# Layer 0 projects raw tokens, and root and shift follow at the banks; x and modulation loads alternate

**Profiler page.** How to read it: one execution, slowest core, us unless ns; L and a number is a source line. 1 busy time by engine, 2 the same in 40 slices (tenths; PEclk the granted TensorE clock), 3 DMA queues, 4 the chain that set the end, 5 groups by cost and what they waited for, 6 DMA issues and landing times.

```text
span 1192.1 us, 20219 instructions
## 1 busy us (share of the span) xinstructions
PE 1154.6 (97%) x8098; PEld 1096.8 (92%) x8098; DVE 619.4 (52%) x1419; ACT 443.0 (37%) x1004; POOL 366.9 (31%) x284
## 2 busy tenths in 40 slices
PE   3989999999999999999999999999999999999996
PEld 2789999989999999999999999998999999999995
DVE  5747876755764523252584355675344451334266
ACT  4433455444453111142353345554445311123231
POOL 0023231254352122223452332124334212223342
PEclk9999999999999999999999999999999999999998
DMA  9522222233310112234452110222121111222334
GB/s 353 209 71 96 75 97 86 91 103 100 132 46 25 35 49 89 94 106 144 154 184 75 40 63 22 92 84 70 63 75 33 36 36 36 101 81 81 124 111 159
DMA packets 42861, 110.80 MB, mean 93 GB/s; under 512 B 6032, under 2 KB 21520, under 8 KB 41488
## 3 DMA queue, kind: packets, MB, share of 16 engines
q1 hardware_dynamic: 38736, 105.58, 26.2%
q10 hardware_dynamic: 4032, 3.93, 0.9%
HBM read 99.27 MB, written 10.22 MB: 92 GB/s over the span
## 4 chain that ended last, share of the span: by engine, by line
PE 89%; DVE 2%; issue 0%; DVEq 0%; ACT 0%; ACTq 0%
PE psum L1114 71%; PE psum L1124 5%; PE psum L1143 5%; PE psum L1132 5%; PE psum L1151 1%; PE psum L1160 1%; PE psum L1261 0%; PE psum L1169 0%; DVE small L198 0%; DVE slots L1707 0%; DVE small L200 0%; DVE xy L1420 0%; PE psum L187 0%; DVE prob L1579 0%; PE psum L1177 0%
## 5 line engine op out<-in xcount | busy, mean ns | idle before, releaser
L288 POOL TENSOR_TENSOR w_lo<-w_raw,w_hi 128x512 fp32r<-128x512 f32 x144 | 203.7, 1434 | 639.7 <-ACT w_hi L282 633.3
L1114 PE MATMUL psum<-h_hi,w_hi 128*128 128x384 f32 x1680 | 350.7, 343 | 0.5 <-ACT w_hi L282 0.5
L1114 PE MATMUL psum<-h_lo,w_hi 128*128 128x384 f32 x1680 | 350.1, 340 | 0.0
L1114 PE MATMUL psum<-h_hi,w_lo 128*128 128x384 f32 x1680 | 326.8, 335 | 0.0
L1114 PEld LDWEIGHTS psum<-h_hi,w_hi 128*128 128x128 f32 x1680 | 286.7, 188 | 13.7 <-issue 9.4
L1114 PEld LDWEIGHTS psum<-h_hi,w_lo 128*128 128x128 f32 x1680 | 294.7, 188 | 0.0
L1114 PEld LDWEIGHTS psum<-h_lo,w_hi 128*128 128x128 f32 x1680 | 290.1, 188 | 4.1 <-issue 4.0
L282 ACT CAST w_hi<-w_raw 128x512 fp32r<-128x512 f32 x144 | 82.0, 618 | 164.0 <-PE psum L1114 145.1
L1007 ACT ACTIVATE prob<-prob,stat 128x512 f32<-128x512 f32 (+2 forms) x144 | 96.4, 671 | 85.8 <-DVE stat L1579 85.6
L1589 DVE TENSOR_SCALAR prob<-prob,stat 128x512 f32<-128x512 f32 (+1 forms) x144 | 82.4, 572 | 6.5
L1420 DVE SCALAR_TENSOR_TENSOR xy<-xy,silu 128x1024 f32<-128x1024 f32 x56 | 83.9, 1539 | 3.3 <-DMA xy<-in_w_mod 1.9
(11 more groups left out here) (119 smaller groups left out, 1078.1 us busy)
## 6 DMA issues: line engine op xcount, KB each, us to landing
w_raw<-in_w_tiles SPq DMA_DIRECT2D x72, 512.0 KB, 3.3
xy<-in_w_mod SPq DMA_DIRECT2D x32, 512.0 KB, 4.4
table<-in_rpb SPq DMA_DIRECT2D x48, 192.0 KB, 3.4
slots<-in_w_mod SPq DMA_DIRECT2D x8, 1024.0 KB, 6.3
table<-in_w_tiles SPq DMA_DIRECT2D x16, 512.0 KB, 3.5
xy<-in_xT SPq DMA_DIRECT2D x8, 576.0 KB, 7.2
slots<-in_xT SPq DMA_DIRECT2D x8, 384.0 KB, 4.8
x_kept<-xy SPq DMA_DIRECT2D x8, 384.0 KB, 5.3
```

The lines of the kernel that those rows point to most:

```text
L288: nc.gpsimd.tensor_tensor(w_lo[:, w % 2, a:b], RAW[raw_at(w)][:, a:b], w_hi[:, w % 2, a:b], ALU.subtract).then_inc(s.lo_ready, 1)
L1114: return nc.tensor.matmul(psum[:, bank, 0:CH], a[:, w % 2, k, :], h[:, k, cols], start=(turn == 0 and k == order[0]), stop=(turn == 2 and ...
```

**Starting point.**

- Time, median of 3 runs: 1193.2 us (1192.88 to 1195.06)
- Span of the profiled execution: 1192.1 us
- TensorE matmul busy: 1154.6 us (97%)
- VectorE busy: 619.4 us (52%)
- ScalarE busy: 443.0 us (37%)
- GpSimd busy: 366.9 us (31%)
- DMA: 110.80 MB, mean 93 GB/s
- Chain that ended last: 89% TensorE, of it 71% line 1114

**Task.**

```python
def rmsnorm(x, g):
    xf = x.astype(jnp.float32)
    y = xf * lax.rsqrt(jnp.mean(xf * xf, axis=-1, keepdims=True) + EPS)
    return (y * g.astype(jnp.float32)).astype(x.dtype)

def modulate(x, cond, g, w_mod, b_mod):
    mod = jax.nn.silu(cond) @ w_mod + b_mod
    shift, scale, gate = jnp.split(mod[:, None, :], 3, axis=-1)
    return rmsnorm(x, g) * (1 + scale) + shift, gate

def project(x, cond, g, w_mod, b_mod, w_in):
    h, gate = modulate(x, cond, g, w_mod, b_mod)
    return split_proj(h @ w_in), gate

def latent_layer(x, c, kc, vc, kd, vd, g, w_mod, b_mod, w_in, w_out, w_s, b_s, w_conv, sink, rpb):
    parts, gate = project(x, c, g, w_mod, b_mod, w_in)
    ya, yb = branches_ab(parts[:7], w_s, b_s, w_conv)
    ...
    yc = window_attn(cq, ck, cv, kc, vc, sink) * jax.nn.silu(cz)
    yd = neighbourhood_attn(...) * jax.nn.silu(dz)
    y = jnp.concatenate([ya, yb, yc, yd], axis=-1) @ w_out
    return x + gate * y
```

**Patch.** In layer 0 the matmuls now read the tokens times `scale` alone: the high part is a ScalarE activation of x with a scale for each row of k, the low part is one VectorE operation. The shift goes in as four extra columns ahead of chunk 0 (two each for latent and context), so that the products of chunk 0 have 388 columns. For every step of layer 0, VectorE multiplies the bank in place by the root (`scale_tokens`), and the readers of the bank add the projected shift (`put`, `tanh_part`, `finish_part`). The gate parts (names ending in z) are written by ScalarE twice, once as value and once as tanh. In the start stage, the loads of x and of `w_mod` alternate, squares and root run beside the projection, and the root is spread over the partitions after it. The later layer is as before. The core of the diff:

```diff
+EXTRA = 4
...
-        h_hi = sb("h_hi", [P, KT, T], F32R)
-        h_lo = sb("h_lo", [P, KT, T], F32R)
+        h_hi_all = sb("h_hi", [P, KT, EXTRA + T], F32R)
+        h_lo_all = sb("h_lo", [P, KT, EXTRA + T], F32R)
+        h_hi, h_lo = h_hi_all[:, :, EXTRA:], h_lo_all[:, :, EXTRA:]
+        rstd0 = sb("rstd0", [P, T])
+        shifts = sb("shifts", [P, N_IN, 2])
...
+        def extra(layer, c):
+            return EXTRA if layer == 0 and c == 0 else 0
+        def bank_of(n, c):
+            return (3 if n == 1 else 0) + c
+        def projected(layer, n, c):
+            at = extra(layer, c)
+            return psum[:, bank_of(n, c), at:at + CH]
+        def made(s, layer):
+            return s.rowed if layer == 0 else s.chunk_done
+        def factor(part):
+            return -SCALE if part[1] == "q" else 0.5 if part[1] == "z" else 1.0
...
-        first_rstd = slots[:, 6]
-        first_scaled = (slots[:, 9], slots[:, 10])
         AHEAD = 3
...
+        PARTS = ([(slice(0, CH), 0)], [(slice(CH, DEC_SEQ), 0), (CTX, 1)])
+        ROW_BANK, TURN_BANK, SUM_BANK = 6, 7, 7
+        SPREAD_BANK = (6, 7, 6)
         def first_count(k, i):
...
+            return len(PARTS) * k + i + 1
         def sync_start(sp):
...
+            def load_rows(k):
                 if k >= 3:
                     sp.wait_ge(wmod_used, k - 2)
                 sp.dma_start(wmod_sb[:, k % 3], w_mod0[k]).then_inc(wmod_in[k % 3], 16)
...
+            def load_first(k):
+                sp.dma_start(xy[:, k], xT[k]).then_inc(x_in[k], 16)
+            sp.dma_start(cond_sb, cond).then_inc(cond_in, 16)
+            load_rows(0)
+            sp.dma_start(ident[:, :], ident_c).then_inc(consts_in, 16)
+            load_first(0)
+            sp.dma_start(bmod_sb, b_mod).then_inc(consts_in, 16)
+            sp.dma_start(layer_g[:, :, :], norm_g).then_inc(consts_in, 16)
+            load_weights(sp, 0, 0)
+            load_weights(sp, 0, 1)
+            for k in range(1, KT - 2):
+                load_rows(k)
+                load_first(k)
+            for k in range(KT - 2, KT):
+                load_first(k)
+            for k in range(KT - 2, KT):
+                load_rows(k)
+            sp.wait_ge(signals[0].lo_ready, 3)
+            load_weights(sp, 0, 2)
             sp.dma_start(row_mask[:, :, :], row_c).then_inc(masks_in, 16)
             sp.dma_start(col_mask[:, :, :], col_c).then_inc(masks_in, 16)
             sp.dma_start(fin_g[:, :], final_g).then_inc(masks_in, 16)
         def pool_start(pool):
...
+            s = signals[0]
+            for i, (a, b) in enumerate(w_halves(0)):
+                for w in range(2):
+                    pool.wait_ge(s.hi_ready, 2 * i + w + 1)
+                    nc.gpsimd.tensor_tensor(w_lo[:, w, a:b], RAW[w][:, a:b], w_hi[:, w, a:b],
+                                            ALU.subtract).then_inc(s.lo_ready, 1)
             pool.wait_ge(masks_in, 16 * 3)
         def scalar_start(act):
+            s = signals[0]
...
+                act.wait_ge(x_in[k], 16)
+                act.wait_ge(s.scaled, k + 1)
+                for cols, cnd in PARTS[i]:
+                    last = nc.scalar.activation(h_hi[:, k, cols], xy[:, k, cols], ACT.Identity,
+                                                scale=mods[:, 0, KT + k, cnd:cnd + 1])
+                last.then_inc(s.h_hi_ready, 1)
...
+            act.wait_ge(cond_in, 16)
+            nc.scalar.activation(tanh_c, cond_sb, ACT.Tanh, scale=0.5).then_inc(cond_tanh, 1)
+            copy_row(0)
+            high_half(act, 0, 0, (0,))
+            make_high(0, 0)
+            high_half(act, 0, 1, (0,))
+            make_high(0, 1)
+            square(0)
+            for k in range(1, KT):
+                copy_row(k)
+                if k < KT - 1:
+                    square(k)
+                make_high(k, 0)
+                make_high(k, 1)
+                if k == 1:
+                    high_half(act, 0, 0, (1,))
+                    high_half(act, 0, 1, (1,))
                 if k == KT - 2:
+                    square(KT - 1)
                     act.wait_ge(pro_half, 1)
                     high_half(act, 0, 2, (0,))
+            for c in range(NCH):
+                copy_rstd(c)
...
-            def project(k, c):
+            def project(k, c, n):
...
+                    pe.wait_ge(s.lo_ready, 2 * (k // 4) + n + 1)
+                if c < 2:
+                    pe.wait_ge(s.h_lo_ready, first_count(k, c))
+                at = extra(0, c)
+                cols = slice(EXTRA + c * CH - at, EXTRA + (c + 1) * CH)
+                for w, h in ((w_hi, h_hi_all), (w_hi, h_lo_all), (w_lo, h_hi_all)):
+                    last = nc.tensor.matmul(psum[:, bank_of(n, c), 0:at + CH], w[:, n, k, :], h[:, k, cols],
+                                            start=(k == 0 and w is w_hi and h is h_hi_all),
+                                            stop=(k == KT - 1 and w is w_lo), skip_group_check=True)
+                if k == KT - 1:
+                    last.then_inc(s.chunk_done, 1)
+                if (k, c, n) == (KT // 2 - 1, NCH - 1, 1):
+                    last.then_inc(pro_half, 1)
...
+                if c == 0:
+                    pe.wait_ge(mod_taken, KT)
...
+            make_rows(0)
             pe.wait_ge(consts_in, 16 * CONSTS)
...
             turn_row(0)
...
+            for k in range(KT):
+                if k == KT - 1:
+                    for c in range(NCH):
+                        sums(c)
+                project(k, 0, 0)
+                project(k, 0, 1)
+                if k + 1 < KT:
+                    make_rows(k + 1)
+                project(k, 1, 0)
+                if k + 1 < KT:
+                    turn_row(k + 1)
+                project(k, 1, 1)
+                project(k, 2, 0)
+                project(k, 2, 1)
...
         def vector_start(dve):
             s = signals[0]
...
                 dst = mods[:, 0].rearrange("p (a k) c -> p a k c", a=3)[:, 0:2, k, :]
                 own(nc.vector.tensor_tensor(dst, sums, dst, ALU.add))
                 settle()
...
+                nc.vector.tensor_scalar(mods[:, 0, KT + k], mods[:, 0, KT + k], 1.0, layer_g[:, 0, k:k + 1],
+                                        ALU.add, ALU.mult).then_inc(s.scaled, 1)
+                shift = mods[:, 0, k:k + 1, :].broadcast_to([P, 2, 2])
+                hi, lo = (h[:, k, 0:EXTRA].rearrange("p (r c) -> p r c", r=2) for h in (h_hi_all, h_lo_all))
+                own(nc.vector.tensor_copy(hi, shift))
+                settle()
+                own(nc.vector.tensor_tensor(lo, shift, hi, ALU.subtract))
+                settle()
+                dve.wait_ge(s.scaled, k + 1)
             def make_low(k, i):
                 dve.wait_ge(s.h_hi_ready, first_count(k, i))
...
+                for cols, cnd in PARTS[i]:
+                    last = nc.vector.scalar_tensor_tensor(h_lo[:, k, cols], xy[:, k, cols],
+                                                          mods[:, 0, KT + k, cnd:cnd + 1], h_hi[:, k, cols],
+                                                          ALU.mult, ALU.subtract)
                 last.then_inc(s.h_lo_ready, 1)
+            def add_square(k):
+                dve.wait_ge(x_squared, k + 1)
+                if k > 1:
+                    dve.wait_ge(squares_added, k - 1)
+                if k < KT - 1:
+                    nc.vector.tensor_tensor(squares, squares, square_of(k), ALU.add).then_inc(squares_added, 1)
+                    return
+                for c in range(NCH):
+                    nc.vector.tensor_tensor(squares[:, cols_of(c)], squares[:, cols_of(c)], square_of(k)[:, cols_of(c)],
+                                            ALU.add).then_inc(squares_added, 1)
             own(nc.vector.memset(silu_c, 0.0))
             nc.vector.memset(ones[:, :], 1.0).then_inc(pro_ones, 1)
@@ -711,17 +770,14 @@
             for cnd in range(2):
                 own(nc.vector.tensor_copy(mods[:, :, :, cnd], bmod_sb))
-            for k in range(1, KT - 1):
-                dve.wait_ge(x_squared, k + 1)
-                if k > 1:
-                    dve.wait_ge(squares_added, k - 1)
-                nc.vector.tensor_tensor(squares, squares, square_of(k), ALU.add).then_inc(squares_added, 1)
-            dve.wait_ge(x_squared, KT)
-            dve.wait_ge(squares_added, KT - 2)
-            for c in range(NCH):
-                nc.vector.tensor_tensor(squares[:, cols_of(c)], squares[:, cols_of(c)], square_of(KT - 1)[:, cols_of(c)],
-                                        ALU.add).then_inc(squares_added, 1)
-            take_mods(0)
+            for k in range(KT):
+                take_mods(k)
+                make_low(k, 0)
+                make_low(k, 1)
+                if 0 < k < KT - 1:
+                    add_square(k)
+                if k == KT - 2:
+                    add_square(KT - 1)
             dve.wait_ge(pro_sums, TT)
             ms, rstd = small[:, 0, 0:TT], small[:, 1, 0:TT]
```

(111 more changed lines are left out.)

113 lines of the change are left out of this document (14 added, 99 removed).

**After the run.** The edit cost 3.0% of the run time.

The kernel after takes 1229.7 us (median of 4 runs, 1228.67 to 1230.69), the kernel before 1193.1 us: 1.030 times as long, 95% interval 1.0288 to 1.0312. It was forecast faster, at 1186.5 us; it is 36.6 us slower. The profiled executions have spans of 1192.1 us and 1228.0 us.

A forecast was written before the change was run, and what follows sets the result against it. TensorE was taken to set the end, its one large hole being the start. From 1193.2 us, 10.7 us for the earlier start came off and 4 us for VectorE and extra columns were added: 1186.5 us, between 1179 and 1195.

The forecast's parts named there:

- First projection at about 13 us, 21 us earlier: Start of layer 0: with first w_mod piece and x slice loaded first, projection starts at about 13 us instead of 34.09.
- 5 to 5.5 us a slice: Start stage: each slice's chain from projection to low part takes 5 to 5.5 us, seven bringing the last low part to about 51.
- The later steps near 62.5 us, 10.7 us earlier: Join of start and layer 0: shared later steps begin near 62.5 us instead of 73.23, with 6 us for root, spreading, copy, first bank.
- the 56 to 57 us of the forecast: End of the start's slices: matmuls to about 54 us, plus 2 to 3 us for work behind a TensorE that has only just begun.
- 3 us for VectorE in layer 0: Layer 0's steps: 47 us more VectorE work from bank multiplies makes TensorE wait only where VectorE is full; charged 3 us.
- Slowest way, 1198 us: Attention steps: VectorE falls behind, banks and scores late by 1 us at some 18 step pairs, slower start; slower by over 0.2%: 0.13.
- 1 us for four more columns: Layer 0's matmuls: the four extra columns were charged 1 us.

The follow-up runs named there:

- less well ordered version: Kernel after with start and layer orders mended and spatial-gating root ahead of the bank multiply, 1202.2 us; with 21 modulation products of layer 0 cut to 2 columns, 1193.5 us.

**Why the prediction was wrong.**

The change was forecast to gain, 1186.5 us within 1179 to 1195; it takes 1229.7 us. The main cause is order: the change ties three engines' queues together in layer 0. VectorE now waits at every step for that step's matmuls, so it can't do its long modulation products (for the scales and shifts of the next modulation, 2.5 to 4.4 us a pair) ahead; ScalarE's bank reads wait for VectorE; and the scores' bias, the normalising and the copies of probabilities, which TensorE waits for, stand behind both. Put alone on the kernel before, with tiny operations in place of the multiply, this order costs 18 us (1211.7 us); 62.6 us of VectorE work that nothing waits for cost 6 to 7 us (1200.3 us). The same loop with a bank multiply costs 31 us (1225.0 us).

- **First projection at about 13 us, 21 us earlier: right.** It starts at 12.26 us instead of 34.09 us.
- **5 to 5.5 us a slice: right for the later ones, short on the whole.** The later slices take 5.43 to 5.56 us, the first three 7.73, 6.83 and 7.00 us; from the seventh to the eighth it is 7.39 us, with the sums in it. The eighth slice begins at 57.65 us. Two things make the first three long. TensorE's first products come 0.32 us apart instead of 0.17 us. Products come 0.32 us apart again from 27.5 to 31 us, where the granted clock is 0.52, that is the lower level, 1.2 GHz; so the first ones probably ran at it too, though the profile shows 1.00 there. TensorE had been busy 2.60 of the first 12 us. The Trainium skill, in "TensorE: Matmul & The Clock Gate", Part 1, says that a monitor halves the clock of an engine that has been idle; the trace agrees as far as these spacings show it. The second slice came late at the full clock: two low parts and the square sum took VectorE 2.17 and 2.44 us beside GpSimd's weight split, 1.15 and 1.35 us a slice later.
- **The later steps near 62.5 us, 10.7 us earlier: 3.3 us too good.** They begin at 65.82 us, 7.4 us earlier (later steps: all column tiles behind the first two). The slices end about 6 us later than the 56 to 57 us of the forecast, and root, spreading and first bank behind them take about 3 us instead of 6. And 4.7 us of the gain are lost in the first of them, whose second weight half stood on ScalarE behind six bank copies that wait for VectorE (2.29 us idle and a clock at 0.66 in the stretch from 66 to 76 us); with that half split earlier, the second step began 5.1 us sooner.
- **3 us for VectorE in layer 0: this is the step that failed.** Layer 0's steps lose 41.3 us, that first one included. The term was sized by how full VectorE is ("TensorE waits for it only where VectorE is full"). It is not full on the whole: busy 259.92 of 400 us from 100 to 500 us. A version of the kernel before with 62.6 us of free-running VectorE work was busier, 277.26 us, and lost 6 to 7 us in all. Only within a stall is VectorE busy nearly without a pause, 9.2 of 10.0 us from 105.3 to 115.3 us, and a share over 25 or 400 us does not show that. Fullness over such stretches was the wrong measure; the right question was what stands in the line between the end of a step's matmuls and the next thing that TensorE needs, and how much slack there was. The profile before could have said it: the first transposes already waited 0.45 us for the normalising, so the slack there was nought.
- **Low clock: no term for it.** The mean granted clock fell from 0.994 to 0.982, 30 us more at the lower level. In layer 0's steps 28.2 of the 41.3 us lost are waits of TensorE and 13.1 us are slower running. In a version with the orders mended (1194.4 us), where the granted clock of this stretch is 1.00, TensorE is still busy 4.9 us longer than before, so my estimate for the clock is the other 8 us. It fell around the waits of 2.29, 7.18, 3.72 and 3.05 us (0.66 from 66 to 76 us, 0.54 from 115.3 to 120, 0.55 from 261 to 267, 0.79 from 344 to 352) and stayed at 1.00 around those of 2.94 and 3.22 us (152 to 165 and 169 to 182 us). So a stall here can cost more than its length, but need not.
- **Slowest way, 1198 us: right in kind, far too small.** It named late banks and scores, at 1 us for a pair of steps. In fact a few steps lose 3 to 7 us each (steps 13, 18, 20, 32 and 44) and most lose nothing.
- **1 us for four more columns: too small.** They cost about 0.1 us for each column tile, 2.3 us in some 21 tiles, where no stall hides it.

That most of the rest can be had back by order too is shown by mending orders alone. With all work of the change kept, and only the sequence of operations on ScalarE, VectorE and TensorE changed, the time fell from 1229.7 to 1194.4 us: 35 us, level with the kernel before (ratio 1.001). Its start is 11.4 us earlier than before, 4.0 us of the 35, and its layer 0 loses 10.3 us instead of 41.3. These 10.3 us are not shown to be order: some 2 us are the four columns, and TensorE still idles 6.4 us instead of 1.1. With the modulation products cut to 2 columns in a less well ordered version (1193.5 us), layer 0 lost 9.8 us, 6.5 of them at one misplaced rotary operation, 6 us long on VectorE and GpSimd. The mended orders were not tried on the kernel before; in its layer 0 they have little to win, since TensorE idles 1.1 us of 438.2 there.

What stays open: how the 11.1 us between the order alone (18.7 us lost in layer 0) and order with bank multiply (29.8 us), and the 11.5 us from there up to the kernel after (41.3 us), split among the multiply's work, double gate writes, shifts and the join of start and layer; of the join alone it is known that its first step loses 4.7 us. The parts don't add up: order and load together cost 6 us more than the sum of the two alone.

**What to carry to other kernels.**

An operation put on a shared engine is priced by what it makes wait, not by its length or by the engine's busy share: look for the step's tightest hand-over, measure its slack, and see whether the new wait lets an engine no longer run ahead. When one queue is made to wait for another, move what needs neither in front of the wait, and put long pieces where the next urgent one is farthest. A gain at the start need not reach the end: of 5.1 us won by splitting a weight half earlier, 2.6 us were left behind layer 0's steps, while 9.8 us won by a shorter chain were kept. So line up the same matmul at both places. And old work in a line can be as costly as the new: cutting the modulation products gave back 25 us, cutting the new multiply 11 us.

**What the runs showed of the hardware.**

The VectorE operation on 128x1024 float32 with both inputs in SBUF takes 1.28 us alone and up to 2.3 us beside a GpSimd tensor operation: the pair that took 2.48 us took 4.39 us while GpSimd split weights (3.49 us). The Trainium skill's "GPSIMD Engine Reference", section 1, Specifications, says that GpSimd's interfaces to SBUF are shared with VectorE and contend with instructions with two SBUF inputs; the trace agrees. I had not expected it in a stall: the 1.9 us more stood exactly in front of the first scores. The 128x384 multiplies, sorted by whether GpSimd ran beside them, show which operand matters. With both inputs in SBUF (the version with load alone) the median is 558 ns alone and 1367 ns beside GpSimd, 745 ns in the mean. With its bank in PSUM, as in the change, it is 567 ns alone and 563 ns beside it. The change's own multiply therefore does not pay for GpSimd's work, but the modulation products in its line do.
